# Three plain tile pairs at the opening of each feed-forward layer of a two-layer hybrid network, and high parts of plain weights on ScalarE

**Trace summary.** How to read it: one execution, slowest core, us unless ns; L and a number is a source line. 1 busy time by engine, 2 the same in 40 slices (tenths; PEclk the granted TensorE clock), 3 DMA queues, 4 the chain that set the end, 5 groups by cost and what they waited for, 6 DMA issues and landing times.

```text
span 2986.8 us, 43900 instructions
## 1 busy us (share of the span) xinstructions
PE 2837.9 (95%) x16863; PEld 2278.7 (76%) x16863; DVE 1473.7 (49%) x2286; ACT 1120.3 (38%) x1948; POOL 1642.2 (55%) x1216
## 2 busy tenths in 40 slices
PE   6998999989899999999999898999999799999998
PEld 5887878877678888888787666666687688888887
DVE  5555453433945555431402678745517655555324
ACT  3434441331344444100202665777713344443001
POOL 2445533654777776444533555545536777775542
PEclk9998999989999999999999999999999899999998
DMA  4100011022122223331421000000011222224311
GB/s 149 47 23 1 16 29 50 22 78 64 39 81 84 84 78 116 116 97 47 123 71 29 2 1 2 1 2 1 16 36 36 85 80 81 84 82 158 98 51 69
DMA packets 225245, 173.91 MB, mean 58 GB/s; under 512 B 10424, under 2 KB 209597, under 8 KB 224957
## 3 DMA queue, kind: packets, MB, share of 16 engines
q1 hardware_dynamic: 223469, 171.47, 18.7%
q10 hardware_dynamic: 1616, 0.21, 0.0%
HBM read 136.00 MB, written 31.46 MB: 56 GB/s over the span
## 4 chain that ended last, share of the span: by engine, by line
PE 79%; DVE 9%; ACT 4%; POOL 3%; issue 3%; DMA 1%; SPq 0%; DVEq 0%; ACTq 0%; POOLq 0%
PE PS L2329 26%; PE PS L2922 24%; PE PS L3047 4%; PE PS L3068 4%; PE PS L2635 3%; PE PS L3121 3%; PE PS L3087 3%; DVE X L1956 2%; ACT X L1474 1%; PE PS L2477 1%; DVE X L1846 1%; DVE X L2227 1%; DVE X L1634 1%; PE PS L2460 1%; PE PS L2357 1%
## 5 line engine op out<-in xcount | busy, mean ns | idle before, releaser
L629 POOL TENSOR_TENSOR WH<-WR,ONES 128x1024 fp32r<-128x1024 f32 (+1 forms) x112 | 262.0, 2340 | 636.1 <-PE PS L2329 439.9
L632 POOL TENSOR_TENSOR WL<-WR,WH 128x1024 fp32r<-128x1024 f32 (+1 forms) x112 | 277.4, 2477 | 8.8
L934 POOL TENSOR_SCALAR X<-X,STAT,SM 128x640 f32<-128x640 f32 (+6 forms) x215 | 179.2, 843 | 172.7 <-DVE STAT L2238 172.6
L2329 PE MATMUL PS<-YH,WH 128*128 128x512 f32 x864 | 269.6, 393 | 3.4 <-POOL WL L632 2.3
L2329 PE MATMUL PS<-YL,WH 128*128 128x512 f32 x864 | 267.0, 390 | 0.0
L2329 PE MATMUL PS<-YH,WL 128*128 128x512 f32 x864 | 266.5, 390 | 0.0
L1983 DVE SCALAR_TENSOR_TENSOR X<-PS,PTF,X 128x1023 f32<-128x1023 f32 (+1 forms) x176 | 221.4, 1277 | 19.5 <-ACT X L1326 8.4
L1486 ACT ACTIVATE Z<-PS 128x512 f32<-128x512 f32 (+2 forms) x336 | 170.9, 540 | 145.6 <-PE PS L3068 144.3
L798 POOL TENSOR_TENSOR WL<-WR,WH 128x512 fp32r<-128x512 f32 x120 | 157.9, 1316 | 101.2 <-ACT WH L1348 101.1
L2922 PE MATMUL PS<-YH,WH 128*128 128x512 f32 x480 | 190.5, 397 | 17.3 <-ACT SM L1345 17.0
L2329 PEld LDWEIGHTS PS<-YH,WH 128*128 128x128 f32 x864 | 161.4, 188 | 39.6 <-issue 4.2
(11 more groups left out here) (466 smaller groups left out, 6655.7 us busy)
## 6 DMA issues: line engine op xcount, KB each, us to landing
WR<-in_ffn_w_up_dram SPq DMA_DIRECT2D x88, 512.0 KB, 5.0
mid_scratch<-X SPq DMA_DIRECT2D x44, 512.0 KB, 2.6
WR<-in_hy_w_in_dram SPq DMA_DIRECT2D x28, 512.0 KB, 3.8
WR<-in_ffn_w_down_dram SPq DMA_DIRECT2D x32, 448.0 KB, 3.7
X<-mid_scratch SPq DMA_DIRECT2D x28, 512.0 KB, 4.7
Z<-mid_scratch SPq DMA_DIRECT2D x16, 512.0 KB, 7.8
WR<-in_ffn_w_down_dram SPq DMA_DIRECT2D x16, 512.0 KB, 3.8
WR<-in_nsa_w_in_dram SPq DMA_DIRECT2D x14, 512.0 KB, 3.8
```

The costliest lines, as they stand in the source:

```text
L629: pool.tensor_tensor(WH[:, slot, 0:k, :], raw[:, slot, 0:k, :], ONES[:, :].unsqueeze(1).broadcast_to([P, k, P]), ALU.mult).then_inc(w_hi, 1)
L632: pool.tensor_tensor(WL[:, slot, 0:k, :], raw[:, slot, 0:k, :], WH[:, slot, 0:k, :].bitcast(f32), ALU.subtract).then_inc(w_split, 1)
L934: pool.tensor_scalar(score_buf(p, i, 0, w), score_buf(p, i, 0, w), STAT[:, 2, n % 8:n % 8 + 1], GATE[:, qt, gate:gate + 1], ALU.mult, ALU. ...
L2329: ins = pe.matmul(PS[:, bank + 2 * slot + a, :], w[:, slot, i, :], y[:, i, a * HALF:(a + 1) * HALF], start=(nth == 0 and w is WH and y is ...
```

**Timings so far.**

| what | value |
|---|---|
| time, median of 3 | 2985.27 us (2983.44 to 2989.94) |
| the profiled execution's own time / its span | 2988.6 us / 2986.8 us |
| TensorE busy | 2837.9 us, 95% |
| GpSimd busy | 1642.2 us, 55% |
| VectorE busy | 1473.7 us, 49% |
| ScalarE busy | 1120.3 us, 38% |

**Reference program.**

```python
def conv_ffn(h, w_up, conv_w, conv_b, w_down):
    u = causal_dwconv(h @ w_up, conv_w, conv_b)
    gate, up = jnp.split(u, 2, axis=-1)
    return (jax.nn.silu(gate) * up) @ w_down

def reference(x, ...):
    h = x
    for layer in range(DEPTH):                     # DEPTH = 2
        y = rms_norm(h, norm_mix[layer])
        y = hybrid_mixer(y, ...) if layer % 2 == 0 else nsa_mixer(y, ...)
        h = h + y
        h = h + conv_ffn(rms_norm(h, norm_ffn[layer]), ffn_w_up[layer], ffn_conv[layer], ffn_conv_bias[layer], ffn_w_down[layer])
    return rms_norm(h, norm_final)
```

**Modification.** Pairs 0, 1 and 2 are plain, and the other 19 fast. The high parts of the plain weights of pairs 1 and 2 are made by ScalarE, and GpSimd makes only their low parts. GpSimd has an order of its own for the first fast pair (`opening_combine`), which makes the three weight differences first. `T4F`, the fourth sum of activations, moves to the buffer `WR`, and is made once the plain weights of pair 2 are split. The second unit of pair 2 does the right half of the tokens first, and tells ScalarE when a quarter of its products is behind it (`quadrant_used`). The order of instructions at the opening is rewritten on all engines; the loop itself stays, with one pass fewer on ScalarE, VectorE, GpSimd and in the loads.

```diff
-    PLAIN = 2
+    PLAIN = 3
...
-        T4F = XF[:, 12 * SEQ:14 * SEQ].rearrange("p (k n) -> p k n", k=4)
+        T4F = WR[:, :, :, :].rearrange("p s k n -> p (s k n)").rearrange("p (k n) -> p k n", k=4)
...
# loads (SyncE)
                 raw_pair(2, 0)
+                sp.wait_ge(w_split, n0 + 4)
+                raw_pair(3, 1)
                 store(0)
+                store(1)
                 sp.wait_ge(t_lo_dve, 8 * l + 8 + DELTA)
-                raw_pair(3, 1)
-                with sp.Fori(0, (FT - 4) // 2) as i:
+                raw_pair(4, 0)
+                sp.wait_ge(st_sum, 4 * (fast_no(l, 3) + 1) + DELTA)
+                raw_pair(5, 1)
+                store(2)
+                with sp.Fori(0, (FT - 6) // 2) as i:
...
# GpSimd
+            def lower_half(n, slot, k, raw):
                 pool.wait_ge(w_hi, n + 1)
                 pool.tensor_tensor(WL[:, slot, 0:k, :], raw[:, slot, 0:k, :], WH[:, slot, 0:k, :].bitcast(f32),
                                    ALU.subtract).then_inc(w_split, 1)
...
-                pool.wait_ge(raw_landed[1], 32 * raw_count(l, 1, 0) + DELTA)
-                for s in range(2):
-                    pool.wait_ge(gemm_done, n0 + 1 + s)
-                    halves_of(n0 + 2 + s, s, MT, WR2)
...
+                def opening_combine(j, par, half):
...
+                    pool.wait_ge(raw_landed[par], half * 32 + 32 * raw_count(l, par, 0) + DELTA)
+                    pool.wait_ge(t_sum, 16 * l + 12 + DELTA2)
+                    pool.tensor_tensor(WXF[:, 0], a11, a21, ALU.subtract).then_inc(st_sum, 1)
+                    pool.wait_ge(st_sum, p * 4 + 1 + DELTA)
+                    pool.tensor_tensor(WXF[:, 1], a22, WXF[:, 0], ALU.subtract).then_inc(st_sum, 1)
+                    pool.wait_ge(st_sum, p * 4 + 2 + DELTA)
+                    pool.tensor_tensor(WXF[:, 2], a12, WXF[:, 1], ALU.subtract).then_inc(st_sum, 1)
+                    lower(WXL[:, 0], WXF[:, 0], WXH[:, 0], 1)
+                    pool.wait_ge(st_sum, p * 4 + 3 + DELTA)
+                    lower(WXL[:, 1], WXF[:, 1], WXH[:, 1], 2)
+                    lower_half(n0 + 5, 1, MT, WR)
+                    lower(WXL[:, 2], WXF[:, 2], WXH[:, 2], 3)
+                    lower(part4(WL, 0), a11, part4(WH, 0), 4)
+                    lower(part4(WL, 1), a12, part4(WH, 1), 5)
+                    lower_t(1, 16)
+                    lower(part4(WL, 3), a22, part4(WH, 3), 6)
+                    pool.wait_ge(gemm_done, n0 + 6)
+                    pool.tensor_tensor(S1F, a21, a22, ALU.add).then_inc(st_sum, 1)
+                    pool.wait_ge(st_sum, p * 4 + 4 + DELTA)
+                    lower(part4(WL, 2), S1F, part4(WH, 2), 7)
...
+                lower_half(n0 + 2, 0, MT, WR2)
+                lower_half(n0 + 3, 1, MT, WR2)
                 lower_t(0, 8)
-                combine(2, 0, 1, first=True)
+                lower_half(n0 + 4, 0, MT, WR)
+                opening_combine(3, 1, 1)
+                combine(4, 0, 2)
...
# ScalarE
+                def plain_upper(n, s, raw):
+                    act.activation(WH[:, s, :, :], raw[:, s, :, :], ACT.Copy).then_inc(w_hi, 1)
+
                 upper_t(0)
+                act.wait_ge(raw_landed[1], 32 * raw_count(l, 1, 0) + DELTA)
                 act.wait_ge(gemm_done, n0 + 1)
+                plain_upper(n0 + 2, 0, WR2)
                 tap(0, 0, pair_ps(0, 0))
                 act.wait_ge(gemm_done, n0 + 2)
+                plain_upper(n0 + 3, 1, WR2)
                 tap(0, 1, pair_ps(0, 1))
                 upper_t(1)
+                act.wait_ge(raw_landed[0], 32 * raw_count(l, 0, 1) + DELTA)
+                act.wait_ge(gemm_done, n0 + 3)
+                plain_upper(n0 + 4, 0, WR)
                 upper_t(2)
                 silu(0, n0 + 1)
+                upper_sum(3, WXH[:, 0], WXF[:, 0], 1)
+                upper_sum(3, WXH[:, 1], WXF[:, 1], 2)
+                act.wait_ge(gemm_done, n0 + 4)
+                plain_upper(n0 + 5, 1, WR)
+                upper_sum(3, WXH[:, 2], WXF[:, 2], 3)
                 tap(1, 0, pair_ps(1, 0))
+                tap(1, 1, pair_ps(1, 1))
+                upper_raw(3, 1, 1, 0, 1)
+                upper_raw(3, 1, 1, 1, 3)
                 upper_t(3)
                 silu(1, n0 + 3)
                 upper_raw(3, 1, 1, 3, 6)
+                tap(2, 0, pair_ps(0, 0))
+                upper_sum(3, part4(WH, 2), S1F, 4)
+                first_copy(3, 1)
+                tap(2, 1, pair_ps(0, 1))
+                upper_raw(4, 0, 2, 0, 1)
+                silu(2, n0 + 5)
...
# VectorE
                 gated(0)
-                dve.wait_ge(w_split, n0 + 4)
-                sums(lambda m: T4F[:, m, :], lambda m: yh(m + 4), lambda m: TF[:, 1, m, :], ALU.subtract, False)
-                sums(lambda m: T4F[:, m, :], lambda m: T4F[:, m, :], lambda m: yl(m + 4), ALU.add)
                 for m in range(4):
                     dve.wait_ge(t_hi, base + 8 + m + 1 + DELTA2)
                     dve.tensor_tensor(TL[:, 2, m, :], TF[:, 2, m, :], TH[:, 2, m, :].bitcast(f32), ALU.subtract).then_inc(t_lo_dve, 1)
+                dve.wait_ge(w_split, n0 + 6)
+                sums(lambda m: T4F[:, m, :], lambda m: yh(m + 4), lambda m: TF[:, 1, m, :], ALU.subtract, False)
+                sums(lambda m: T4F[:, m, :], lambda m: T4F[:, m, :], lambda m: yl(m + 4), ALU.add)
                 conv(1, 0, 0, pair_ps(1, 0))
+                conv(1, 1, 1, pair_ps(1, 1))
+                gated(1)
                 for m in range(4):
                     dve.wait_ge(t_hi, base + 12 + m + 1 + DELTA2)
                     dve.tensor_tensor(YL[:, m, HALF:], T4F[:, m, :], YH[:, m, HALF:].bitcast(f32), ALU.subtract).then_inc(t_lo_dve, 1)
-                conv(1, 1, 1, pair_ps(1, 1))
-                partial_sums(2, 0)
-                gated(1)
-                lower_right(2, 0)
-                lower_left(2, 0)
+                conv(2, 0, 0, pair_ps(0, 0))
+                conv(2, 1, 1, pair_ps(0, 1))
+                partial_sums(3, 1)
+                gated(2)
+                lower_right(3, 1)
+                lower_left(3, 1)
+                step(4, 0)
...
# TensorE
+                lowers = (4, 4, 5, 5, 7, 7, 7) if opening else (1, 3, 3, 6, 6, 6, 7)
...
-                fast_pair(l, 2, 0)
+                for s in range(2):
+                    pe.wait_ge(w_split, n0 + 5 + s)
+                    pe.wait_ge(psum_free, n0 + 1 + s)
+                    pieces = [(1, 0, 4), (1, 4, MT), (0, 0, MT)]
+                    for a, lo, hi in pieces:
+                        for k in range(lo, hi):
+                            for w, y in ((WH, YH), (WH, YL), (WL, YH)):
+                                ins = pe.matmul(PS[:, 2 * s + a, :], w[:, s, k, :], y[:, k, tok_half(a)],
+                                                start=(k == 0 and w is WH and y is YH), stop=(k == MT - 1 and w is WL))
+                        if s == 1 and hi == 4:
+                            ins.then_inc(quadrant_used, 1)
+                    ins.then_inc(gemm_done, 1)
                 fast_pair(l, 3, 1)
```

More of the change, by code:

```diff
@@ L317, in hybrid_nsa_program @@
         t_sum, t_hi, t_lo_pool, t_lo_dve = kdone, dec_ready, qd_ready, u_ready
+        quadrant_used = bc_dif
         f_stored, raw_landed, f_landed = vt_ready, [qk_ready, kt_ready], [wk_ready, nwk_ready, smm_ready, o_ready]
@@ L501, in ffn_loads @@
                 raw_pair(2, 0)
+                sp.wait_ge(w_split, n0 + 4)
+                raw_pair(3, 1)
                 store(0)
+                store(1)
                 sp.wait_ge(t_lo_dve, 8 * l + 8 + DELTA)
-                raw_pair(3, 1)
-                with sp.Fori(0, (FT - 4) // 2) as i:
+                raw_pair(4, 0)
[3 more added lines that the diff above has]
+                with sp.Fori(0, (FT - 6) // 2) as i:
                     for par in range(2):
-                        j = i * 2 + (4 + par)
-                        sp.wait_ge(st_sum, i * 8 + (4 * (fast_no(l, 2 + par) + 1)) + DELTA)
+                        j = i * 2 + (6 + par)
+                        sp.wait_ge(st_sum, i * 8 + (4 * (fast_no(l, 4 + par) + 1)) + DELTA)
                         raw_pair(j, par)
-                        store(i * 2 + (1 + par))
+                        store(i * 2 + (3 + par))
                 sp.wait_ge(st_sum, 4 * last + DELTA)
@@ L630, in halves_of @@
                                    ALU.mult).then_inc(w_hi, 1)
+                lower_half(n, slot, k, raw)
+            def lower_half(n, slot, k, raw):
                 pool.wait_ge(w_hi, n + 1)
@@ L788, in lower_t, with lower, combine @@
                         pool.tensor_tensor(TL[:, t, m, :], TF[:, t, m, :], TH[:, t, m, :].bitcast(f32), ALU.subtract).then_inc(t_lo_pool, 1)
-                def combine(j, par, half, first=False, last_t=False):
+                def opening_combine(j, par, half):
+                    p = fast_no(l, j)
+                    raw = RAW[par]
+                    a11, a12, a21, a22 = [part4(raw, w) for w in range(4)]
```

(85 more changed lines are left out.)

**Estimate beforehand.** The prediction took TensorE to set the pace in the fast pairs, and waits on VectorE, ScalarE and GpSimd plus a low clock to slow the openings: 2985 - 41 + 5.5 + 8 = 2957 us, range 2948 to 2970 us.

**Effect.** The edit saved 1.5% of the run time.

The changed kernel takes 2942.08 us (median of 4, 2938.06 to 2946.94) against 2986.20 us for the kernel before (median of 4), a ratio of 0.9852 with a 95% interval of 0.9831 to 0.9874: 44 us faster, where 28 us were forecast.

A forecast was written before the change was run, and what follows sets the result against it.

The forecast's parts named there:

- TensorE sets the pace in the loop: Feed-forward loop over fast pairs: TensorE bounds it, 1560 matmuls in 355.54 and 353.91 us, 0.228 us each, without a gap.
- 24 more matmuls for 5.5 us: Added plain pair: 96 matmuls in place of 84, 24 more over both layers, adding 5.5 us to the path.
- 41 us lost in the two openings, all of it regained: Openings of both feed-forward layers: 20.7 us lost per layer to gaps, waits and low clock, about 41 us, all subtracted.
- 4 us per layer left over, 8 us in all: Changed openings: some 4 us per layer remain from ScalarE's first-product copy, the fifth pair's late load and GpSimd's seven low parts.
- GpSimd loses its high parts: Openings: the high parts of the second pair, 2.50 us each on GpSimd, go to ScalarE.
- The way to the other side, a queue behind the fourth operand: First fast pair: fourth operand waits for plain weights, VectorE's convolutions queue behind; stall stays, matmuls add, 2991 us; slower: 0.03.

**Why the prediction had the direction and the main mechanism, and a third too little of the gain.**

The main cause of the 44 us: TensorE no longer stands, and no longer runs at a lowered clock, between the plain and the fast pairs of the two feed-forward layers. From the start of pair 1 to the start of the down projection the two layers together took 851.2 us before and 807.0 us after, 44.1 us less, against 44.1 us in the measured medians. Neither the third plain pair nor the move of the high parts to ScalarE does this alone; most of it comes when the engines' lists are reordered around the third pair. By the same stretch, one profile each, against the kernel before:

| kernel | stretch, us | gained |
|---|---|---|
| before | 851.2 | |
| high parts of plain weights on ScalarE alone | 844.2 | 7.0 |
| third plain pair alone, old order | 841.6 | 9.6 |
| third plain pair and ScalarE, old order | 839.9 | 11.3 |
| third plain pair and new order, high parts on GpSimd | 821.3 | 29.9 |
| all three | 807.0 | 44.1 |

The new order on top of the third pair is the largest part, 20.3 us (29.9 less 9.6), or 32.8 us if ScalarE already has the high parts. ScalarE's share is 14.2 us with the new order and 1.7 us without it, where up to 3 us of it were lost to the clock; the medians of whole runs give 17.6 and 10.7 us, since the rest of the kernel varies too. The new order without the third pair was not tried, nor its lists one by one, nor the move of the fourth operand's sums to another buffer, so what carries the 20 us within the new order is argued from the traces only.

- **TensorE sets the pace in the loop: right.** In the changed kernel it runs at 0.2267 us per matmul (359.05 us for 1584) without a gap.
- **24 more matmuls for 5.5 us: right.** At 0.2267 us each they are 5.4 us, all on the path.
- **41 us lost in the two openings, all of it regained: the mechanism right, the term too small.** The step that failed here is the count of matmuls. The prediction took the chain's row of 1560 matmuls for all that were left of 1680, and so had 120 done in the first 48.0 us. The window shows 108: the last 12 run beside VectorE's work for the down projection and stand in no row of the chain. The loss there was 48.0 - 108 x 0.2267 = 23.5 us per layer, not 20.7. Another 1.9 us was taken for pace: the first layer's 1560 matmuls took 355.54 us, the second's 353.91, and the granted clock was 0.96 in the first 42 us of the first layer's row. The pace of the unbroken stretches gives 50 us in all: 851.2 us, less 2 x 1764 matmuls at 0.2267 us, 799.8, and less 1.5 us at the ends.
- **4 us per layer left over, 8 us in all: wrong, nothing was left.** The prediction named ScalarE's copy of the first product, the late load of the fifth pair and GpSimd's low parts behind it. TensorE waited for none of them. The copy was done 0.8 us before it was needed. ScalarE could start on the fifth pair's weights at 809.8 us, and their first low part was made at 811.9 us, 10 us before TensorE began that pair at 822.1 us. The prediction placed the sums for the fourth activation operand at 792 to 802 us and their low parts at 815 us; they came at 785.8 to 791.9 and 804.1 us, with pair 1 having begun 3.5 us sooner. Its 10 us for the sums are what they took in the kernel before, where GpSimd ran beside them (VectorE, kernel before):

```profile
783.68 4.69 DVE L1956 TENSOR_TENSOR X<-YH,X 128x512 f32<-128x512 f32 x4
788.40 5.58 DVE L1956 TENSOR_TENSOR X<-X,YL 128x512 f32<-128x512 f32 x4
...
804.20 6.63 DVE L2044 TENSOR_TENSOR YL<-X,YH 128x512 fp32r<-128x512 f32 x4 [2.06 <-ACT YH L1316]
```

In the changed kernel the sums took 3.58 and 2.50 us and the low parts 3.58, and four of VectorE's sums ahead of them fell from 10.62 to 4.70 us:

```profile
755.13 4.70 DVE L2000 TENSOR_TENSOR X<-X,YH 128x512 f32<-128x512 f32 x4
...
785.76 3.58 DVE L2000 TENSOR_TENSOR WR<-YH,X 128x512 f32<-128x512 f32 x4
789.37 2.50 DVE L2000 TENSOR_TENSOR WR<-WR,YL 128x512 f32<-128x512 f32 x4
...
800.48 3.58 DVE L2090 TENSOR_TENSOR YL<-WR,YH 128x512 fp32r<-128x512 f32 x4
```

- **GpSimd loses its high parts: seen, and half understood.** They were counted as GpSimd's time. They were also time in which VectorE stood. With them put back on GpSimd, and all else new, the sums were 8.0 us later within the stretch (34.3 against 26.3 us after its start). Their low parts were then done 53.6 us into it, close to the 52 us of the prediction's schedule, the load that waits for their buffer followed, TensorE waited 6.0 us in three places in the first layer, and 14.2 of the 44.1 us were gone.
- **The way to the other side, a queue behind the fourth operand that makes it 2991 us: did not happen.** That operand was ready at 804.1 us, and TensorE came to the two products that need it at about 816.7 us (an estimate: 60 matmuls of 0.2267 us from the first fast one at 803.1 us). It is the right place to be afraid of, though: with three plain pairs and the old order its low parts were done only at 817.6 us, the load took 6.4 us, and TensorE went on without a gap only from 840.8 us.

The two misses have one sign and add up: 9 us of loss that was not counted and 8 us that was not left over, against a gain that was 16 us larger than forecast. With both put right the prediction's sum would have been 2985 - 50 + 5.4 = 2940 us; 2942.1 us were measured.

**What to carry to other kernels.**

Work that hides a preparation is worth only as much as the orders of the preparing engines let them use it: the third plain pair was worth 9.6 us over both layers with the old order and 29.9 us with one that puts first what can be made while the weight buffers are still in use. The 20.3 us between them belong to all the rewritten lists together. When a change takes one engine's work out of another's way, as here GpSimd's out of VectorE's, cost the other engine's work at its uncrowded duration, not at that of the rows before. And count the work on both sides of a row of the chain from a window, since the chain leaves an engine before that engine is done.

**What the runs showed of the hardware.**

GpSimd and VectorE in turn. Before, four GpSimd passes of 2.50 to 2.73 us each ran beside VectorE's four sums, which took 10.62 us. With GpSimd idle four sums of the same shape took 2.49 us, 0.62 us each (the kernel with three plain pairs, all high parts on GpSimd and the old order):

```profile
760.18 2.73 POOL L632 TENSOR_TENSOR WL<-WR,WH 128x1024 fp32r<-128x1024 f32 x1
```

```profile
784.51 2.49 DVE L1974 TENSOR_TENSOR WR<-YH,X 128x512 f32<-128x512 f32 x4
```

So a sum of 0.62 us stood through about one whole GpSimd pass each time. The Trainium skill, page "SBUF — State Buffer", section "Who interferes with whom", says that a VectorE instruction with two SBUF inputs contends with a GpSimd instruction that reads SBUF, and that the port pair they share is an exclusive lock; the trace agrees, with 2.66 us per sum in place of 0.62.

A gap costs more than its length. In the first opening of before, 16.5 us of waits cost 23.5 us; after a gap the matmuls came 0.43 us apart instead of 0.227, which is the lower of the two clocks, 1.2 in place of 2.4 GHz (timeline, TensorE, every second matmul, and the window from 804 to 812 us, in which the granted clock was 0.63):

```profile
804.29 0.63 PE L2922 MATMUL PS<-YL,WH 128*128 128x512 f32 x1
...
805.15 0.63 PE L2922 MATMUL PS<-YH,WH 128*128 128x512 f32 x1
...
804.00:812.00 8.00, 8.00 (x24) 6.19 (x24) 7.80 (x5) 3.45 (x6) 6.21 (x4) 0.63 0.00 1
```

The surcharge was 7.0 us with the waits in several pieces, and 3.0 us when GpSimd was held back by 16 more passes and almost all of them, 15.2 of 16.8 us, were one gap. It is not the same each time: behind the last gap of the opening the same 1476 matmuls took from 334.87 to 337.78 us in the stretches of three kernels. The Trainium skill, page "TensorE: Matmul & The Clock Gate", section "What's actually happening", ties this clock to how busy the engine was just before; these rows agree with it.
